# Trunk layer with routed experts: the first item's slots, the gates and the biases computed elsewhere

### Which function is being tuned?

```python
h = rms_norm(x, norm_mix_g)
u_s5, q, k, v, g_ret, gate_a, gate_b = split(h @ w_in)
y_a = s5_mixer(u_s5, ...) @ w_branch_s5
y_b = (silu(g_ret) * group_norm(retention(q, k, v))) @ w_branch_ret
x = x + (sigmoid(gate_a) * y_a + sigmoid(gate_b) * y_b) @ w_out      # 512 x 1024
h2 = rms_norm(x, norm_ffn_g)
top_vals, top_idx = top_k(h2 @ router_w + router_b, 4)               # 4 of 32 experts
gates = softmax(top_vals)
for e in range(32):                                  # rows of h2 that chose e, blocks of 128
    gu = h2[rows] @ w1[e] + b1[e]                    # 1024 x 2048
    a = min(gu[::2], 7) * sigmoid(1.702 * min(gu[::2], 7)) * (clip(gu[1::2], -7, 7) + 1)
    y[rows] += (a @ w2[e] + b2[e]) * gates[rows, e]  # 1024 x 1024
return rms_norm(x + y, norm_final_g)
```

### What does the change do?

The first item holds slots of expert 0, so its slot numbers are taken from the counts of expert 0 (`first_c`, `sel`, bank `fs0`, `get_0`); the table of all items is finished behind the first gather. The rows in DRAM get 32 more columns with the gates of their token, and each gather brings them; the gate table and its products are dropped. The last tile's normalized rows move from VectorE to ScalarE, with the gain multiplied on VectorE (`gained_rows`). The conversion of `b1` moves from GpSimd to ScalarE and VectorE. The first two expert chunks are loaded before the last trunk chunk, rounded among the merged parts and split on VectorE between row tiles. Several buffers and ring slots change places.

```diff
-FIRST_BEFORE = ((2, "yb7"), (3, "yb7"), (7, "ya7"), (9, "ya7"))
-FIRST_BESIDE = ((0, "wo6"), (6, "wo6"), (1, "wo7"))
-FIRST_BEHIND = ((8, "wo7"), (4, "wo7"), (5, "wo7"))
+FIRST_EARLY = ((0, "yb7"), (1, "yb7"))
+FIRST_BESIDE = ((2, "wo6"), (3, "wo6"))
+FIRST_BEHIND = ((6, "wo7"), (4, "wo7"), (8, "wo7"), (9, "wo7"))
...
+                if n == N_TRUNK - 1:
+                    for c, last in FIRST_EARLY:
+                        first_load(c, last)
...
-            sp.wait_ge(b1_zero, 1)
+            sp.wait_ge(*full("ya7"))
             for half in range(2):
                 sp.dma_start(b1_raw[half * E:(half + 1) * E, :], b1).then_inc(b1_in, 16)
...
-            pool.memset(b1_raw, 0.0).then_inc(b1_zero, 1)
-            pool.wait_ge(b1_in, 32)
-            linear = b1_raw[0:2 * E, :].rearrange("p (a t n) -> p a t n", a=2, t=2)[:, :, 1, :]
-            step(pool.tensor_scalar(linear, linear, 1.0, 0.0, ALU.add, ALU.add))
-            pool.wait_ge(*emptied("ya7"))
-            step(pool.tensor_copy(b1_hl, b1_raw))
-            TT(b1_hl[E:2 * E, :], b1_raw[E:2 * E, :], b1_hl[E:2 * E, :].bitcast(F32), ALU.subtract)\
...
             def gather_first():
...
-                pool.wait_ge(slots_ready, 1)
-                pool.indirect_dma_start(xe, None, h2_dram, bass.IndirectOffsetOnAxis(get_i[:, 0:1], 0),
+                pool.wait_ge(first_ready, 1)
+                pool.indirect_dma_start(xe, None, h2_dram, bass.IndirectOffsetOnAxis(get_0[:, 0:1], 0),
                                         bounds_check=token_bound, oob_is_err=False).then_inc(moved, 16)
+                pool.wait_ge(gates_out, 32)
+                pool.indirect_dma_start(xe[:, D:D + E], None, gate_dram,
...
             def fetch_gate(i):
-                pool.tensor_copy(gate_1[:, :], gate_i[:, bass.ds(i, 1)]).then_inc(gate_here, 1)
+                e = pool.value_load(item_e[0:1, bass.ds(i, 1)], min_val=0, max_val=E - 1)
+                pool.tensor_copy(gate_1[:, :], xe[:, bass.ds(e + D, 1)]).then_inc(gate_here, 1)
...
             for k in range(KD):
                 act.wait_ge(*emptied(f"ya{k}"))
+                act.activation(mg_hi[k], mg[:, k, :], ACT.Copy).then_inc(mg_rounded, 1)
+                if k in (1, 5):
+                    round_first(k // 4)
...
+            act.wait_ge(b1_in, 32)
+            act.activation(linear, linear, ACT.Identity, bias=ones[0:2 * E, 0:1]).then_inc(b1_one, 1)
+            act.wait_ge(b1_one, 1)
+            act.wait_ge(b1_zero, 1)
+            act.activation(b1_hl, b1_raw, ACT.Copy).then_inc(b1_rounded, 1)
...
+            dve.memset(b1_raw[2 * E:P, :], 0.0).then_inc(b1_zero, 1)
...
             for i in range(NT - 1):
                 merged_rows(2 * i + 2)
                 tile_rstd(i)
                 tile_choice(i)
                 normed_rows(i)
+                if i:
+                    split_first(i - 1)
+                if i == NT - 2:
+                    dve.wait_ge(h2_out[1], 16)
+                    gained_rows(0)
                 merged_rows(2 * i + 3)
+            gained_rows(1)
...
-            normed_rows(NT - 1)
...
             dve.wait_ge(*full("rk0"))
+            step(STT(first_c, hot[:, :, 0], float(SLOT_0), rk_cum[:, :, 0], ALU.mult, ALU.add))
+            TT(sel, con("slot_id").unsqueeze(1).to_broadcast([P, NT, P]), bc(first_c, P), ALU.is_equal).then_inc(sel_ready, 1)
...
             dve.wait_ge(*emptied("rk0"))
+            dve.wait_ge(*full("fs0"))
+            TS(get_0[:, :], bk("fs0")[:, 0:1], float(NO_TOKEN), None, ALU.add).then_inc(dve_emptied, 1)
+            dve.wait_ge(*emptied("fs0"))
+            dve.sem_inc(first_ready, 1)
...
+            pe.wait_ge(first_ready, 1)
             rows(16)
-            pe.wait_ge(gates_ready, 1)
-            b = start("tg0")
+            b = start("tb0")
             for c in range(NC):
...
+            pe.wait_ge(tab_ready, 1)
+            pe.wait_ge(*emptied("gT0"))
```

More of the change, by code:

```diff
@@ L51 @@
 T_SLOTS = (0, 1, 5)
-OUT_SLOTS = (4, 10, 5, 0)
+OUT_SLOTS = (8, 9, 5, 0)
 OUT_FREE = ("z3", "z3", "yb7", "ya3")
 T_HI = (2, 3)
-EXPERT_0 = 4
+EXPERT_0 = 6
 W1C, W2C = 8, 4
@@ L65 @@
 NO_TOKEN = 1 << 13
+SLOT_0 = 1 << 10
 PAR = {}
@@ L142 @@
 _jobs("rk", 1, "V")
+_jobs("fs", 1, "V")
 _jobs("tb", 1, "V")
-_jobs("tg", 1, "V")
 _jobs("gT", 1, "V")
@@ L170, in build @@
 def build(nc, x, pos, wt, we, par, s5bc, s5cc, b1, b2, rw, g_ffn, g_fin, cst, dmask, out):
-    h2_dram = nc.dram_tensor("h2_rows", (SEQ, D), F32).ap()
+    h2_dram = nc.dram_tensor("h2_rows", (SEQ, D + E), F32).ap()
+    gate_dram = nc.dram_tensor("gate_rows", (SEQ, E), F32).ap()
     sum_dram = nc.dram_tensor("sums", (SEQ, D), F32).ap()
@@ L195, in build @@
         ring = large("ring", RING * CH)[:, :].rearrange("p (s n) -> p s n", s=RING)
-        big = [large(f"big{i}", 4096) for i in range(6)]
-        uT = sb("uT", [P, 4, SEQ])
+        big = [large(f"big{i}", 4096 + (E if i == 1 else 0)) for i in range(6)]
+        uT = large("uT", 4 * SEQ)[:, :].rearrange("p (c t) -> p c t", c=4)
         par_s = sb("par_s", [P, N_PAR])
@@ L214, in build @@
         w_lo = [rounded(f"w_lo{i}", "ring", i * CH, CH)[:, :] for i in range(RING)]
[L215 removed]
+        xn = big[1][:, 0:4096].rearrange("p (i d) -> p i d", i=NT)
         rot_a, rot_b = big[1][:, 0:512], big[1][:, 512:1024]
@@ L218, in build @@
         ret = vt
-        siga = big[1][:, :].rearrange("p (k t) -> p k t", k=KD)
+        siga = big[1][:, 0:4096].rearrange("p (k t) -> p k t", k=KD)
         pos_i = big[2][:, 0:512].bitcast(I32)
@@ L231, in build @@
         mg = big[4][:, :].rearrange("p (k t) -> p k t", k=KD)
-        mg_hi, mg_lo = rounded("mg_hi", "ring", 8 * CH, KD, SEQ), rounded("mg_lo", "big4", 0, KD, SEQ)
+        mg_half = [rounded(f"mg_hi{i}", "ring", n * CH, KQ, SEQ) for i, n in enumerate((4, 10))]
+        mg_hi = [mg_half[k // KQ][:, k % KQ, :] for k in range(KD)]
+        mg_lo = rounded("mg_lo", "big4", 0, KD, SEQ)
         x2 = big[0][:, :].rearrange("p (i d) -> p i d", i=NT)
@@ L266, in build @@
         bb = sb("bb", [P, 2, GP * GRP])
-        xe, ye = big[1][:, 0:D], big[1][:, D:2 * D]
-        b1_hl = rounded("b1_hl", "big1", 2048, 2 * DFF)[:, :]
+        xe, ye = big[1][:, 0:D + E], big[1][:, D + E:2 * D + E]
+        b1_hl = rounded("b1_hl", "big1", 2 * D + E, 2 * DFF)[:, :]
         x_hi, x_lo = (rounded(f"x_{n}", "big2", i * D, KD, P) for i, n in enumerate(("hi", "lo")))
-        b1_raw = big[2][:, 2048:4096]
+        b1_raw = ring[:, 11, :]
         w_hi = [rounded(f"w_hi{i}", f"big{3 + i // 2}", (i % 2) * CH, CH)[:, :] for i in range(N_HI)]
@@ L276, in build @@
         pick = rounded("pick", "big0", CH + 3 * NC5, P)[:, :]
-        flat_u = uT[:, :, :].rearrange("p c t -> p (c t)")
-        gvec = flat_u[:, 0:D]
+        flat_u = uT.rearrange("p c t -> p (c t)")
+        out_hi = [rounded("out_hi0", "uT", 0, CH)[:, :], rounded("out_hi1", "big2", CH, CH)[:, :]]
+        gvec = big[5][:, 3072:4096]
         b2_s = flat_u[0:E, D:2 * D]
@@ L311, in build @@
         digits = spare[:, NA:NA + 2 * (NA // P) * (N_ITEMS + 1)].rearrange("p (a v t) -> p a v t", v=2, t=N_ITEMS + 1)
[L312 to L316, removed]
+        sel = tmp_tile(P, NT * P // 2).bitcast(BF16).rearrange("p (i s) -> p i s", i=NT)
+        tok = tmp_tile(P, NT).bitcast(BF16).rearrange("p (i v) -> p i v", v=2)
+        first_c = tmp_tile(P, NT)
+        gTs = tmp_tile(E, SEQ)
+        assert at[0] <= 3072
         top_v = sb("top_v", [P, NT, 8])
@@ L327, in build @@
         get_i = sb("get_i", [P, N_ITEMS + 1], I32)
+        get_0 = sb("get_0", [P, 1], I32)
         get_1, put_1 = sb("get_1", [P, 1], I32), sb("put_1", [P, 1], I32)
@@ L350, in build @@
         gn_var, gn_std = sem("gn_var"), sem("gn_std")
+        xg_ready = sem("xg_ready")
         h2_ready, h2_out = sem("h2_ready"), [sem(f"h2_out{i}") for i in range(NT)]
@@ L354, in build @@
         hot_ready, gte_ready = sem("hot_ready"), sem("gte_ready")
-        digits_ready, gates_ready = sem("digits_ready"), sem("gates_ready")
+        digits_ready = sem("digits_ready")
+        sel_ready, first_ready = sem("sel_ready"), sem("first_ready")
+        gates_out, gates_in = sem("gates_out"), sem("gates_in")
+        rows_begun = sem("rows_begun")
         ended_ready, slots_ready = sem("ended_ready"), sem("slots_ready")
-        gate_table, gate_here = sem("gate_table"), sem("gate_here")
+        gate_here = sem("gate_here")
         sum_out = [sem(f"sum_out{i}") for i in range(NT)]
@@ L362, in build @@
         b1_zero, b1_in, b1_ready = sem("b1_zero"), sem("b1_in"), sem("b1_ready")
+        b1_one, b1_rounded = sem("b1_one"), sem("b1_rounded")
         pick_ready = sem("pick_ready")
@@ L395, in t_high @@
         def t_high(n):
-            return w_hi[n - C_OUT] if C_OUT <= n < C_OUT + 2 else t_hi[n % 2]
+            return out_hi[n - C_OUT] if C_OUT <= n < C_OUT + 2 else t_hi[n % 2]
         def seq(i, c):
@@ L431, in _, with first_load @@
```

(160 more changed lines are left out.)

25 lines of the change are left out of this document (4 added, 21 removed).

### Where does the old version spend its time?

The page is one execution under the profiler, slowest core; times in us unless marked ns, Lnnn a source line. Parts: engine busy times, 40 slices in busy tenths (PEclk is TensorE's granted clock), DMA queues, the critical chain, the costliest instruction groups (busy, mean ns, idle before and its releaser), DMA issues.

```text
span 1675.6 us, 23217 instructions
## 1 busy us (share of the span) xinstructions
PE 1616.7 (96%) x7882; PEld 1344.6 (80%) x7882; DVE 1295.3 (77%) x1034; ACT 1035.6 (62%) x839; POOL 447.7 (27%) x399
## 2 busy tenths in 40 slices
PE   6999999999859999999999999999999999999995
PEld 5799888878648888888888888888888888888883
DVE  5644432266469989999899999899998999989995
ACT  4232323343136777777777777777777777777773
POOL 4959992001201121111221111211112211112111
PEclk9999999999979999999999999999999999999997
DMA  5221122145268999999999999999999999999983
GB/s 220 75 105 51 63 89 101 51 151 204 87 230 314 362 368 371 377 377 365 380 357 377 370 368 375 357 379 369 370 365 372 363 382 374 363 372 360 384 310 106
DMA packets 75762, 478.16 MB, mean 285 GB/s; under 512 B 12848, under 2 KB 12976, under 8 KB 21520
## 3 DMA queue, kind: packets, MB, share of 16 engines
q1 hardware_dynamic: 64304, 454.53, 71.0%
q0 software_dynamic: 9360, 16.81, 4.2%
q10 hardware_dynamic: 2064, 6.35, 1.0%
HBM read 470.68 MB, written 23.07 MB: 295 GB/s over the span
## 4 chain that ended last, share of the span: by engine, by line
PE 92%; DVE 4%; DMA 2%; ACT 1%; issue 1%; POOL 1%; POOLq 0%; SPq 0%; ACTq 0%; DVEq 0%
PE bank L1681 21%; PE bank L1682 21%; PE bank L1685 21%; PE bank L1415 14%; PE bank L1435 3%; PE bank L1626 2%; PE bank L1673 2%; PE bank L1663 2%; PE bank L1669 2%; PE bank L1517 1%; DVE w_lo L1003 1%; PE bank L1506 1%; DMA big<-x 1%; PE bank L1615 0%; PE bank L1557 0%
## 5 line engine op out<-in xcount | busy, mean ns | idle before, releaser
L1227 DVE TENSOR_TENSOR w_lo<-ring,w_hi 128x2048 fp32r<-128x2048 f32 x384 | 871.6, 2287 | 63.5 <-ACT w_hi L898 60.3
L898 ACT ACTIVATE w_hi<-ring 128x2048 fp32r<-128x2048 f32 x384 | 737.3, 1920 | 259.4 <-PE bank L1685 259.4
L1681 PE MATMUL bank<-w_hi,x_hi 128*128 128x512 f32 x1032 | 402.7, 390 | 0.0
L1682 PE MATMUL bank<-w_hi,x_lo 128*128 128x512 f32 x1032 | 402.6, 390 | 0.0
L1685 PE MATMUL bank<-w_lo,x_hi 128*128 128x512 f32 x1032 | 276.2, 389 | 0.0
L1682 PEld LDWEIGHTS bank<-w_hi,x_lo 128*128 128x128 f32 x1032 | 194.0, 188 | 41.3
L1685 PEld LDWEIGHTS bank<-w_lo,x_hi 128*128 128x128 f32 x1032 | 193.7, 188 | 40.6
L1681 PEld LDWEIGHTS bank<-w_hi,x_hi 128*128 128x128 f32 x1032 | 194.2, 188 | 39.0 <-DVE x_lo L1314 0.5
L689 POOL DMA_INDIRECT sums<-big,put x32 | 50.9, 1590 | 647.6 <-ACT big L935 647.6
L1681 PE MATMUL bank<-w_hi,a_hi 128*128 128x512 f32 x512 | 202.1, 395 | 0.0
L1682 PE MATMUL bank<-w_hi,a_lo 128*128 128x512 f32 x512 | 199.4, 389 | 0.0
(11 more groups left out here) (303 smaller groups left out, 2038.0 us busy)
## 6 DMA issues: line engine op xcount, KB each, us to landing
ring<-we SPq DMA_DIRECT2D x389, 1024.0 KB, 7.1
ring<-wt SPq DMA_DIRECT2D x33, 1024.0 KB, 4.8
big<-x ACTq DMA_DIRECT2D x8, 512.0 KB, 8.9
sums<-big SPq DMA_DIRECT2D x4, 512.0 KB, 2.6
h_rows<-big SPq DMA_DIRECT2D x4, 512.0 KB, 2.8
big<-sums SPq DMA_DIRECT2D x4, 512.0 KB, 5.3
out<-big SPq DMA_DIRECT2D x4, 512.0 KB, 2.6
big<-dmask SPq DMA_DIRECT2D x1, 1024.0 KB, 9.3
```

The source lines that it names most:

```text
L898: act.activation(w_hi[hi_slot(s)], ring[:, ring_slot(s), :], ACT.Copy).then_inc(w_rounded, 1)
L1227: TT(w_lo[slot], ring[:, slot, :], w_hi[hi_slot(s)].bitcast(F32), ALU.subtract).then_inc(w_split, 1)
L1681: MM(dst, hi[:, k0 + k, :], w_h[:, k, :], start=(first and k == 0), stop=False)
L1682: MM(dst, lo[:, k0 + k, :], w_h[:, k, :], start=False, stop=False)
```

### What were the times without the change?

| | |
|---|---|
| Median of three runs | 1676.27 us (1674.59 to 1677.05) |
| Profiled execution: its own time, its span | 1677.51 us, 1675.6 us |
| Busy: TensorE, VectorE, ScalarE, GpSimd | 1616.7, 1295.3, 1035.6, 447.7 us |
| TensorE busy in each 100 us from 600 to 1600 us | 100.00 us, granted clock 1.00 |
| DMA share in the same stretches | 0.98 to 0.99 |
| Granted clock, 480 to 490, 490 to 500, 500 to 510 us | 0.75, 0.50, 0.56 |
| GpSimd's waits for a gather of rows, 32 items | 245.3 us |

### What did the forecast say?

TensorE, waiting for VectorE and GpSimd at the change and always busy behind it, was taken as the bound. 4.5 + 6.3 - 1.7 = 9.1, plus 1 us for less half clock: about 10 us, 1666 us, range 1659 to 1672.

### Faster or slower?

The edit cost 1.2% of the run time.

The changed kernel takes 1694.74 us (median of four runs, 1693.58 to 1696.85) against 1675.43 us (four runs): a ratio of 1.0116 with a 95% interval of 1.0098 to 1.0133. It is slower by 19.3 us. The forecast was 1666 us.

A forecast was written before the change was run, and what follows sets the result against it.

The forecast's parts named there:

- What the first expert's start gains reaches the end: From 600 to 1600 us TensorE is busy 100 us of every 100, so the start's gain should reach the end.
- the forecast's terms up to there: Before the first expert product: 4.5 us at the output projection and 6.3 us in routing, less 0.7 us for merged rows.
- The biases off GpSimd bring 4.5 us at the output projection: Start of output projection: 4 us from the long split, 1.5 us of clock and mg_lo, less 1 us for a memset.
- a memset where 1 us was put down: Start of the output projection: the new memset on VectorE was to cost 1 us.
- The slot numbers of the first item come 8.8 us earlier: Routing: get_0 after some 3 us, near 489.5, where VectorE needed 11.7 us from counts to get_i; 8.8 us earlier.
- The first gather gets 2.5 us longer beside the weight stream: Routing: the 4.43 us gather now runs while four chunks stream, where GpSimd waits 7.7 us; gives back 2.5 us.
- 0.7 us for the last merged rows: Counted against the gain: gained_rows and a split delay the last merged rows by about 0.7 us.
- 1 us for the transposed gates: Counted against the gain: TensorE waits about 1 us for gT0 to be emptied before item 1.
- The way to the other side that the forecast named: Early loads, b1 load and inserted splits delay the projection beyond routing's gain, ending near 1680 us; slower by over 0.2%: 0.03.

### Why was the prediction wrong?

The forecast was 10 us less than before; measured were 19.3 us more. The main cause of the outcome is one that no term of the sum had: the 32 columns that the gates needed made one large SBUF buffer 128 bytes longer, and that moved the buffers behind it against the weight ring. TensorE's 512-column products then start 230.4 ns apart instead of 227.1, in the trunk and in all items, with no wait in the profile and at the full granted clock. The 32 columns alone, unused, in the kernel before: 1691.56 against 1676.47 us, 15.1 us more. The change without them (below: without the shift): 1679.45 us, 15.3 us less than with them. 64 columns (256 bytes) in the same place, and 32 columns in front of all buffers, cost nothing measurable (ratios 0.9998 and 1.0007). So it is the distance between buffers that counts: changed by 128 bytes it cost time here, changed by 256 bytes it did not.

The forecast's own steps:

- *What the first expert's start gains reaches the end, since TensorE is busy 100 us of every 100 behind it.* The step that failed, and it failed twice. From 600 to 1600 us nothing held TensorE up, but the busy share hid the rate: TensorE stays at 100% with 4574 matmuls in 1000 us as with 4637. An item took 35.87 us instead of 35.39, some 14 us over 30 items, and the trunk lost 3.6 us. And the gain at the start was gone before that stretch began. The first expert product came 4.8 us earlier (6.3 us without the shift, where the forecast's terms up to there add up to 10.1), but the second item's rows were turned 0.65 us later than before and the third item's 3.7 us later (2.7 without the shift), because of the gates' way through DRAM (below).
- *The biases off GpSimd bring 4.5 us at the output projection.* Right in kind, too large. The last split fell from 6.65 to 2.29 us and the pair ahead of it from 2.98 to 1.47 us, but VectorE then waited 1.11 us for ScalarE, 0.48 us more, and spent 1.76 us on a memset where 1 us was put down. Without the shift the transposes began at 429.18 us instead of 432.19, again at half clock, which lasted longer (24 products in 7.76 us instead of 7.30): 2.5 us were left. The Trainium skill, "SBUF — State Buffer", section "SBUF: two separate sides", has VectorE and GpSimd share one port pair under an exclusive lock; the trace agrees, since the 6.65 us split ran beside a bias subtraction of 4.89 us on GpSimd and took 2.29 us without it.
- *The slot numbers of the first item come 8.8 us earlier.* They stood 2.3 us behind the first routing result, where they stood 11.7 us behind: 9.4 us, so this step was right and a little small.
- *The first gather gets 2.5 us longer beside the weight stream.* The two figures it was taken from, 7.7 and 4.43 us, are 3.3 us apart already. It got 4.9 us longer (9.32 after 4.43 us; 9.82 without the shift). This size could be read beforehand: a gather inside the items landed 10.0 us (median) after its issue. GpSimd's wait, 7.7 us, is not the whole of it, as that begins only behind the 2.4 us (mean) in which GpSimd issues the gather.
- *Against it stand 0.7 us for the last merged rows and 1 us for the transposed gates.* TensorE waited 1.92 us at the latter (2.07 us without the shift), twice what was said. The former was not taken apart.
- *Nothing was put down for the gates' way through DRAM.* The forecast noted the table and its products as dropped, and did not ask what replaces them on GpSimd's queue. Two writes of 64 KB in pieces of 128 bytes took 12 us to land; GpSimd waited for them, gathered the gates in 6 us, and could gather the second item's rows only then, at 527.4 us instead of 519.2. TensorE stood idle for 3.4 us (5.0 us without the shift) and multiplied at half clock after it, and the way from the second item's turned rows to the third's took 38.44 us instead of 35.42 (37.48 without the shift, 35.44 with neither shift nor detour). Without writes and gather of gates the kernel (without the shift, too) took 1673.04 instead of 1679.45 us: 6.4 us.

In steps: from 1676.5 us before, the part that works brings 3.4 us (1673.04 us, ratio 0.9979, interval 0.9970 to 0.9989), the detour of the gates takes 6.4 and the shift 15.3, up to 1694.7 us. These are differences from one kernel to the next and add up by themselves; what bears them out is the 15.1 us of the unused columns alone in the kernel before. A third of the forecast's 10 us was there at all, and that in a kernel that leaves the gates out. The way to the other side that the forecast named, VectorE and ScalarE held up in the projection, did not come about: from the first transposes to the last of the row tiles it took 47.8 us (48.8 without the shift) where it took 48.2.

Open: why the distance of buffers changes the pace, for which pairs, and for which sizes other than 128 and 256 bytes. Other engines are not needed for it. With the unused columns in the kernel before, the trunk's products by `gs_hi` and `gs_lo` are 233.3 ns apart instead of 226.5 also in a stretch of almost 5 us in which VectorE, ScalarE and GpSimd are idle and no DMA moves a byte. By the Trainium skill, same page and section, TensorE never waits on another engine at SBUF; the trace agrees in this stretch. With the shift one buffer later in the kernel before (1699.67 us), a product whose own operands have not moved is slowed too (231.5 ns instead of 226.8), so operands of neighbouring products may play a part. That was not tried. Nor was the length of the first gather taken apart into load and row length (4,224 instead of 4,096 bytes); the load is the likelier reason, since inside the items the gathers of longer rows landed no later (9.0 us after their issue in the median, where the shorter ones took 10.0).

### What carries over to other kernels?

When a change makes a buffer longer, look at what lies behind it. Here 128 bytes cost 15 and 23 us in two places and nothing measurable in a third, and 256 bytes cost nothing. So try the addition padded to 256 bytes, or put it where it moves nothing, and compare the number of matmuls in a long stretch, not TensorE's busy share. What is dropped as work on one engine comes back as a wait elsewhere if its replacement goes through DRAM; price its landing on the queue that the next gather stands in. For a transfer that will run beside a full stream, take the time from issue to landing of the same kind of transfer there.

### What did the runs show of the hardware?

Distances between buffers in SBUF change the pace of TensorE, with TensorE busy throughout and its clock at full: 227.1 ns from product to product as allocated, 229.8 ns with `big2` and what lies behind it 128 bytes further on, 232.0 ns with the move beginning one buffer later, and 227.1 ns with a move of 256 bytes or with all buffers moved together. The weight loads stay at 187 to 188 ns in the median. The effect was up to 23 us of 1677. It is there with all other engines and the DMA queues at rest: 233.3 ns instead of 226.5 in such a stretch of the trunk, with 32 unused columns behind `big1`.

Writing 512 rows of 128 bytes to DRAM, twice, took 10.9 and 12.0 us to land beside the weight stream, about as long as a gather of 128 rows of 4,224 bytes there (9.0 us in the median). That the small pieces are the reason is not shown: in the changed kernel a load of 128 KB, issued at 486.1 us beside the stream, took 12.9 us.
